# Attention heads: negation and weight scaling move from VectorE to ScalarE

## Chip, cores and metric

One core of one Trainium2 chip. The time is the device time in microseconds (us) of one execution; lower is better. The engines are TensorE (PE in the profile, with PEld for its weight loads), VectorE (DVE), ScalarE (ACT), GpSimd (POOL) and the queue of SyncE (SP), which here issues only the loads of the weights.

## The reference, cut to what matters

A network of three blocks of layers on 256 tokens of width 1024, all in float32: a first layer with a mixer of forgetting attention and an S5 scan, a second with an mLSTM mixer, and a hybrid layer with sparse attention, HGRN2 and retention. Behind each mixer stands a hierarchical mixture of experts. Three of the mixers have eight heads whose weights are computed alike. The first, cut:

```python
def one_block(args):                      # forgetting attention, one block of 128 queries
    qb, cb, i = args
    s = jnp.einsum('bhqd,bhkd->bhqk', qb, kh).astype(jnp.float32) * scale
    s = s + cb[..., :, None] - c[..., None, :]
    s = jnp.where(mask, s, -jnp.inf)
    p = jax.nn.softmax(s, axis=-1).astype(vh.dtype)
    return jnp.einsum('bhqk,bhkd->bhqd', p, vh)
```

The third is a softmax over the 64 keys that an index picks. In the second (mLSTM) the exponentials of the decays are multiplied by the scores, and the row is divided by the larger of the absolute value of its sum and exp(-max).

## The kernel before

Each engine has one program, a list of phases in a fixed order; the engines meet through semaphores alone. `Steps` (called `s` or `net.ac`, `net.dv`, `net.po`) lets an engine wait for each of its own instructions before the next. TensorE's results go to eight PSUM banks; `take` waits till a bank is written and `free` gives it back. The weights come through a ring of 12 slots of 1 MB, filled in a fixed order; a slot is loaded again as soon as the products that read it have been done.

The class `Heads` holds the work of eight heads for three phases: `Fox` (forgetting attention, heads of 64), `Mlstm` and `Indexed` (sparse attention, both heads of 128). A head has scores of 256 queries by 256 keys below the diagonal: a block of 128x128 and one of 128x256, side by side as 384 columns. For each head:

- TensorE: `scores(h)` (L523 and a product that adds a bias, L693, L1055 or L1512); `turn_p(g)`, which waits for `p_ready` and transposes three blocks of weights (L533); `head_out(g)` (L541, L543).
- VectorE: `head_max(h)` adds mask and row term (L564, or L560), takes the maxima of the rows (L568), negates them (L571) and tells `max_ready`. `head_scale(g)` waits for `exp_ready`, for mLSTM multiplies by the scores (L582) and forms the denominator (L586, L587), then takes the reciprocal (L588 or L590), scales the two blocks by it (L593) and tells `p_ready`.
- ScalarE, `scalar_heads`, in turn h: the exponentials of head h (L605, for mLSTM also L608), then the copy of the transposed weights of head h-1 out of PSUM (L613), the output of head h-2 (L689, L1051 or L1507), and what the phase puts beside it. At the end of turn 7 it calls `after_exps`: four Gelus in Fox (L848), a Sigmoid of 1536 columns in Mlstm (L1125), nothing in Indexed.

The order of the work around the heads is written out by hand. In `Fox` VectorE alternates between the S5 scan and the heads: two tiles of the scan (`scan_tile`, L978 to L987), then `head_max(h)` and `head_scale(h-1)`. GpSimd turns each scanned tile by two products (L993). TensorE reads the turned tile (L717 to L720), and then computes the input of the tile two further on (L704). After every second tile it does `turn_p`, `head_out` and `scores`. The last lines of TensorE's loop and what follows are

```python
        self.turn_p(pe, HEADS - 1)
        self.head_out(pe, HEADS - 2)
        us = [net.use_unit(pe) for _ in range(2)]
        banks = {}
        pe.wait_ge(self.s("out_kept"), self.base("out_kept") + HEADS - 2)
```

and then the products that mix the heads (L794). VectorE ends its loop with `y_keep(3)` and `head_scale(7)`. In `Mlstm` and `Indexed` `tensor_heads` runs, in each turn g: a piece of another product (`beside`: L1105, L1423), `turn_p(g)`, `head_out(g-1)`, `scores(g+2)`.

Of the kernel before, what the change touches and what calls it, by code (L numbers as in the profile page):

```python
# [12 lines left out]
ACT = mybir.ActivationFunctionType  # L13
# [4 lines left out]
P = 128  # L18
# [456 lines left out]
class Heads:  # L475
# [78 lines left out]
    def head_max(self, dve, h):  # L554
        T, s = self.net.T, self.net.dv
        sm, hs = self.sm[h % 2], self.hs[:, h % 2, :]
        key = (self.tag, "L" if self.mlstm else "S", h)
        t = T.take(dve, key)
        if self.head_row(h, 0) is None:
            s(dve.tensor_tensor(sm, t[:, 0:TRI], self.mask, ALU.add))  # L560
        else:
            for i in range(NT):
                a, n = i * P, (i + 1) * P
                s(dve.scalar_tensor_tensor(sm[:, a:a + n], t[:, a:a + n], self.head_row(h, i),  # L564
                                           self.mask[:, a:a + n], ALU.add, ALU.add))
        T.free(dve, key)
        for i in range(NT):
            s(dve.tensor_reduce(hs[:, i:i + 1], sm[:, i * P:i * P + (i + 1) * P], AX, ALU.max))  # L568
        if self.mlstm:
            s(dve.tensor_tensor(hs[:, 0:2], hs[:, 0:2], self.F_rows[:, :, h], ALU.max))  # L570
        s(dve.tensor_scalar(hs[:, 2:4], hs[:, 0:2], -1.0, None, ALU.mult))  # L571
        dve.sem_inc(self.s("max_ready"), 1)

    def head_scale(self, dve, g):
        T, s = self.net.T, self.net.dv
        p, hs = self.p[g % 3], self.hs[:, g % 2, :]
        dve.wait_ge(self.s("exp_ready"), self.base("exp_ready") + g + 1)
        if self.mlstm:
            t = T.take(dve, (self.tag, "S", g))
            for i in range(NT):  # L580
                a, n = i * P, (i + 1) * P
                s(dve.tensor_tensor_reduce(p[:, a:a + n], p[:, a:a + n], t[:, a:a + n], 1.0, 0.0, ALU.mult,  # L582
                                           ALU.add, hs[:, 4 + i:5 + i]))
            T.free(dve, (self.tag, "S", g))

            s(dve.scalar_tensor_tensor(hs[:, 6:8], hs[:, 4:6], -1.0, hs[:, 4:6], ALU.mult, ALU.max))  # L586
            s(dve.tensor_tensor(hs[:, 6:8], hs[:, 6:8], hs[:, 8:10], ALU.max))  # L587
            s(dve.reciprocal(hs[:, 10:12], hs[:, 6:8]))  # L588
        else:
            s(dve.reciprocal(hs[:, 10:12], hs[:, 4:6]))  # L590
        for i in range(NT):
            a, n = i * P, (i + 1) * P
            s(dve.tensor_scalar(p[:, a:a + n], p[:, a:a + n], hs[:, 10 + i:11 + i], None, ALU.mult))  # L593
        dve.sem_inc(self.s("p_ready"), 1)

    def scalar_heads(self, act):
        net, T, s = self.net, self.net.T, self.net.ac
        for h in range(HEADS + 2):
            if h < HEADS:
                act.wait_ge(self.s("max_ready"), self.base("max_ready") + h + 1)  # L600
                hs = self.hs[:, h % 2, :]
                for i in range(NT):
                    a, n = i * P, (i + 1) * P
                    kw = {} if self.mlstm else {"accum_out": hs[:, 4 + i:5 + i]}
# [4 lines left out]
                act.sem_inc(self.s("exp_ready"), 1)  # L609
            if 1 <= h <= HEADS:  # L610
                g = h - 1
                t = T.take(act, (self.tag, "PT", g))
                s(act.activation(self.pT[g % 2], t[:, 0:TRI], ACT.Copy))  # L613
                T.free(act, (self.tag, "PT", g))
# [11 lines left out]
                self.after_exps(act)  # L626


HEAD_COUNTS = {w: HEADS for w in ("max_ready", "exp_ready", "p_ready", "pT_ready", "out_kept")}
GATE_COUNTS = {"gate_ready": 2 * NT}  # L630


# [1586 lines left out]
class Mixture(Phase):  # L2219
# [3 lines left out]
    def __init__(self, net, n):  # L2223
# [18 lines left out]
        for what, per in self.in_tile.items():  # L2242
            if what[:5] not in ("ready", "freed"):
                counts[what] = 1 + pairs * per
            counts["over_" + what] = 1 + pairs * OVER * per
        self.shared = {"moe": counts}
        a = Arena(net.scratch)

# [729 lines left out]
```

## Time and profile before

| | |
|---|---|
| time, median of 3 runs | 2064.83 us (2064.13 to 2068.94) |
| the profiled execution | 2066.57 us, of which the span shows 2064.7 |
| PE busy | 1850.5 us, 90% |
| PEld busy | 960.8 us, 47% |
| DVE busy | 585.6 us, 28% |
| ACT busy | 335.5 us, 16% |
| POOL busy | 187.1 us, 9% |

The span reaches from the first to the last instruction of the profile; all times in rows are microseconds from its start, those of single forms (minimum/median/maximum) nanoseconds. "L593" is line 593 of the kernel before. A row of the timeline gives start, duration, engine, line, instruction, tile written and tile read, and the number of instructions merged in it; in brackets, how long the engine had idled before and what released it. A DVEq or ACTq there is the engine's queue giving a semaphore. A row of windows gives the stretch, its length, then busy time and number of instructions of PE, PEld, DVE, ACT and POOL, the clock granted to TensorE (1.00 is its full clock), the share of time in which the DMA engines were busy, and GB/s.

### The profile page before, as it was taken

What the parts mean: (1) busy time and instruction counts of PE and PEld (TensorE: products, weight loads), DVE (VectorE), ACT (ScalarE), POOL (GpSimd) and SP (SyncE); (2) the same over time, 40 slices, a digit from 0 to 9 for tenths busy, and PEclk for the clock granted to TensorE, in tenths of its full rate; (3) what the DMA queues carried; (4) which work ended last, traced back from release to release, by engine and by line L of the source; (5) the groups of instructions that cost most, each with busy time, mean ns of one, the idle gap of its engine ahead of it and who ended that gap; (6) DMA issues with size and microseconds to landing.
All of it is one profiled execution on the core that took longest, in us unless ns stands there. A gap on an engine that the chain in (4) does not pass through costs nothing.

```text
span 2064.7 us, 21142 instructions
## 1 busy us (share of the span) xinstructions
PE 1850.5 (90%) x6900; PEld 960.8 (47%) x6901; DVE 585.6 (28%) x1284; ACT 335.5 (16%) x608; POOL 187.1 (9%) x329
## 2 busy tenths in 40 slices
PE   7989789898896896999999999999987999888886
PEld 5544323375663332865676558444433333333332
DVE  8584500278534003133156213001022000000002
ACT  1112211111222111003133100102012111011101
POOL 0131122100001121000000000000000111011100
PEclk9887899998897998999999999999998999999999
DMA  8100569937331796342431434333263999999996
GB/s 313 61 1 2 244 228 391 378 144 292 156 123 63 320 380 278 123 163 82 173 133 41 153 153 163 146 140 130 82 263 137 422 422 422 422 422 422 422 422 250
DMA packets 70426, 468.88 MB, mean 227 GB/s; under 512 B 7832, under 2 KB 12096, under 8 KB 15056
## 3 DMA queue, kind: packets, MB, share of 16 engines
q1 hardware_dynamic: 66000, 457.56, 55.0%
q10 hardware_dynamic: 4352, 10.35, 1.5%
q8 instruction: 44, 0.72, 0.1%
q14 instruction: 30, 0.25, 0.0%
HBM read 466.82 MB, written 1.06 MB: 227 GB/s over the span
## 4 chain that ended last, share of the span: by engine, by line
PE 67%; DMA 14%; DVE 12%; issue 3%; ACT 2%; POOL 1%; ACTq 1%; PEldq 0%; SPq 0%; DVEq 0%; PEld 0%; POOLq 0%
PE bank L238 18%; DMA ring_sb<-stream 14%; PE bank L251 12%; PE bank L2433 11%; PE bank L1423 4%; PE bank L2449 4%; PE bank L2473 3%; PE bank L2330 2%; DVE scratch_sb L1163 2%; PE bank L794 1%; PE bank L1698 1%; DVE scratch_sb L1225 1%; PE bank L261 1%; PE bank L2309 1%; DVE scratch_sb L987 1%
## 5 line engine op out<-in xcount | busy, mean ns | idle before, releaser
L2433 PE MATMUL bank<-ring_sb,scratch_sb 128*64 128x512 f32 x1536 | 352.4, 608 | 66.8 <-DMA ring_sb<-stream 28.8
L251 PE MATMUL bank<-xT_sb,ring_sb 128*128 128x256 f32 x1280 | 281.6, 382 | 14.3 <-DMA ring_sb<-stream 14.3
L251 PEld LDWEIGHTS bank<-xT_sb,ring_sb 128*128 128x128 f32 x1280 | 244.8, 192 | 49.9 <-issue 16.4
L2433 PEld LDWEIGHTS bank<-ring_sb,scratch_sb 128*64 128x64 f32 x1536 | 118.5, 139 | 300.6 <-issue 300.5
L238 PE MATMUL bank<-ring_sb,xT_sb 128*128 128x512 f32 x480 | 209.8, 599 | 0.0
L2473 PE MATMUL bank<-ring_sb,scratch_sb 128*64 128x512 f32 x768 | 171.9, 596 | 10.5 <-ACT scratch_sb L2694 10.5
L238 PE MATMUL bank<-ring_sb,scratch_sb 128*128 128x512 f32 x384 | 167.7, 598 | 6.1 <-ACTq L2062 3.6
L238 PEld LDWEIGHTS bank<-ring_sb,xT_sb 128*128 128x128 f32 x480 | 92.1, 192 | 114.2 <-issue 114.1
L2594 DVE TENSOR_TENSOR scratch_sb<-scratch_sb,bank 128x256 f32<-128x256 f32 (+1 forms) x32 | 17.7, 554 | 432.9 <-PE bank L2433 278.0
L238 PEld LDWEIGHTS bank<-ring_sb,scratch_sb 128*128 128x128 f32 x384 | 73.1, 191 | 98.1 <-issue 90.3
L2449 PE MATMUL bank<-scratch_sb 128*128 128x512 f32 x256 | 118.4, 605 | 0.0
L2694 ACT ACTIVATE scratch_sb<-bank 128x256 f32<-128x256 f32 (+1 forms) x96 | 45.4, 490 | 400.2 <-PE bank L2457 254.4
L2599 DVE COPY scratch_sb<-bank 128x512 f32<-128x512 f32 x32 | 22.1, 691 | 300.2 <-PE bank L2473 300.2
L2473 PEld LDWEIGHTS bank<-ring_sb,scratch_sb 128*64 128x64 f32 x768 | 59.3, 137 | 101.3 <-issue 101.3
L2635 POOL COPY scratch_sb<-scratch_sb 128x512 f32 x64 | 37.2, 611 | 591.7 <-PEq L2352 591.7
L1423 PE MATMUL bank<-ring_sb,xT_sb 128*128 128x512 f32 x192 | 84.5, 592 | 0.0
L2449 PEld LDWEIGHTS bank<-scratch_sb 128*128 128x128 f32 x256 | 46.0, 189 | 71.9 <-issue 71.9
L2642 POOL TENSOR_SCALAR scratch_sb<-iota_sb,scratch_sb 128x64 f32<-128x64 f32 x128 | 71.9, 582 | 0.2
L2330 PE MATMUL bank<-scratch_sb 128*128 128x512 f32 x96 | 46.6, 645 | 10.9 <-DVEq L2540 10.8
L1423 PEld LDWEIGHTS bank<-ring_sb,xT_sb 128*128 128x128 f32 x192 | 36.3, 190 | 42.0 <-issue 41.6
L993 POOL TENSOR_TENSOR ring_sb<-scratch_sb 128x512 f32<-128x512 f32 x32 | 40.5, 1265 | 138.7 <-DVEq L988 137.4
L2697 ACT ACTIVATE scratch_sb<-bank 128x256 f32<-128x256 f32 (+1 forms) x32 | 15.7, 491 | 226.1 <-PE bank L2433 226.1
(386 smaller groups left out, 1636.5 us busy)
## 6 DMA issues: line engine op xcount, KB each, us to landing
ring_sb<-stream SPq DMA_DIRECT2D x432, 1024.0 KB, 9.7
rows_sb<-rows ACTq DMA_DIRECT2D x12, 512.0 KB, 4.5
xT_sb<-xT SPq DMA_DIRECT2D x1, 1024.0 KB, 5.7
x_sb<-x SPq DMA_DIRECT2D x1, 1024.0 KB, 18.8
scratch_sb<-bias_by_distance ACTq DMA_DIRECT2D x1, 1024.0 KB, 5.4
out<-x_sb ACTq DMA_DIRECT2D x2, 512.0 KB, 2.6
scratch_sb<-decay ACTq DMA_DIRECT2D x1, 768.0 KB, 5.3
small_sb<-small SPq DMA_DIRECT2D x1, 640.0 KB, 13.4
```

What stands on the lines that cost most here:

```text
L238: mm = pe.matmul(t[:, :], actT[:, k, i * P:(i + 1) * P], w[:, k % 4, :], start=k == 0, stop=k == kt - 1)
L251: mm = pe.matmul(t[:, m * SEQ:(m + 1) * SEQ], w[:, k % 4, n0:n0 + P], actT[:, k, :], start=k == 0, stop=k == kt - 1)
L993: tt = lambda o, a, b, op: net.po(pool.tensor_tensor(o, a, b, op))
L1163: net.dv(dve.scalar_tensor_tensor(part, w[:, k, :], c, part, ALU.mult, ALU.add))
L1423: mm = pe.matmul(self.gate_bank[:, :], net.xT[:, kk, i * P:(i + 1) * P], w[:, k, :], start=kk == 0, stop=kk == KT - 1)
L2330: mm = pe.matmul(t[:, :], self.src[:, i, k * P:(k + 1) * P], self.pick[i], start=i == 0, stop=i == 1)
L2433: mm = pe.matmul(t[e * TILE:(e + 1) * TILE, :], self.xs[e][:, kk, :], ws[e][:, k, :], start=kk == 0, stop=kk == KT - 1, skip_group_check=True)
L2449: pe.matmul(T.bank[2 * i + c][:, :], self.scatter[:, i * P:(i + 1) * P], self.y[:, c * 512:(c + 1) * 512], start=False, stop=False, skip_g ...
L2473: mm = pe.matmul(T.bank[6 + c][e * TILE:(e + 1) * TILE, :], self.hidT[:, ff, e * TILE:(e + 1) * TILE], ws[e][:, f, c * 512:(c + 1) * 512], ...
L2635: pool.tensor_copy(self.xs[e], self.xg[:, :, bass.ds(at[e] + tile * TILE, TILE)])\
L2642: pool.tensor_scalar(self.weigh[:, i, e * TILE:(e + 1) * TILE], self.net.iota[:, tile * TILE:(tile + 1) * TILE], self.of_pair[:, 0, i, e:e ...
L2694: act.activation(out, src, ACT.Copy).then_inc(self.tile_sem(f"freed{b}", over), 1)
```

## The change

`head_max` no longer negates the maxima: ScalarE does so, with a Copy scaled by -1, before the exponentials of the head. `head_scale` ends after the reciprocal and tells a new semaphore, `inverse_ready`. ScalarE waits for it in its turn for the next head, behind that head's exponentials, scales the two blocks of weights with two Copies whose scale is the reciprocal, and tells `p_ready` itself. A semaphore that counts GpSimd's turns in the expert mixture, `weigh_free`, is shared by its three phases instead of being three.

```diff
@@ head_max
-        s(dve.tensor_scalar(hs[:, 2:4], hs[:, 0:2], -1.0, None, ALU.mult))
         dve.sem_inc(self.s("max_ready"), 1)
@@ head_scale
             s(dve.reciprocal(hs[:, 10:12], hs[:, 4:6]))
-        for i in range(NT):
-            a, n = i * P, (i + 1) * P
-            s(dve.tensor_scalar(p[:, a:a + n], p[:, a:a + n], hs[:, 10 + i:11 + i], None, ALU.mult))
-        dve.sem_inc(self.s("p_ready"), 1)
+        dve.sem_inc(self.s("inverse_ready"), 1)
@@ scalar_heads
                 hs = self.hs[:, h % 2, :]
+                s(act.activation(hs[:, 2:4], hs[:, 0:2], ACT.Copy, scale=-1.0))
                 for i in range(NT):
...
             if 1 <= h <= HEADS:
                 g = h - 1
+                act.wait_ge(self.s("inverse_ready"), self.base("inverse_ready") + g + 1)
+                for i in range(NT):
+                    p = self.p[g % 3][:, i * P:i * P + (i + 1) * P]
+                    s(act.activation(p, p, ACT.Copy, scale=self.hs[:, g % 2, 10 + i:11 + i]))
+                act.sem_inc(self.s("p_ready"), 1)
                 t = T.take(act, (self.tag, "PT", g))
@@
-HEAD_COUNTS = {w: HEADS for w in ("max_ready", "exp_ready", "p_ready", "pT_ready", "out_kept")}
+HEAD_COUNTS = {w: HEADS for w in ("max_ready", "exp_ready", "inverse_ready", "p_ready", "pT_ready", "out_kept")}
@@ Mixture
+        counts["weigh_free"] = pairs * (1 + OVER)
```

## Rows read from the trace of the kernel before

**Rows 1.** Windows: the heads of Fox, Mlstm and Indexed, and the stretch behind Fox.
```profile
core 0: us, PE busy (x) PEld busy (x) DVE busy (x) ACT busy (x) POOL busy (x), PEclk, DMA share, GB/s
89.70:184.60 94.90, 82.87 (x262) 39.21 (x262) 78.85 (x145) 12.56 (x40) 35.41 (x28) 0.75 0.00 1
537.00:596.20 59.20, 56.12 (x247) 43.97 (x247) 31.86 (x123) 20.52 (x45) 0.00 (x0) 0.89 0.21 83
935.00:982.20 47.20, 46.50 (x185) 29.17 (x186) 17.89 (x56) 19.26 (x53) 0.00 (x0) 1.00 0.25 93
184.60:220.30 35.70, 34.54 (x104) 18.40 (x104) 4.91 (x10) 8.20 (x15) 0.00 (x0) 1.00 0.40 160
```

**Rows 2.** Timeline, VectorE in one head of Fox.
```profile
100.44 0.83 DVE L571 TENSOR_SCALAR ring_sb<-ring_sb 128x2 f32<-128x2 f32 x1
...
101.62 0.68 DVE L593 TENSOR_SCALAR ring_sb<-ring_sb 128x128 f32<-128x128 f32 x2
```

**Rows 3.** Timeline, GpSimd at the same time.
```profile
98.64 2.61 POOL L993 TENSOR_TENSOR ring_sb<-scratch_sb 128x512 f32<-128x512 f32 x2 [2.33 <-DVEq L988]
```

**Rows 4.** Single lines: durations in ns (minimum/median/maximum), first and last start.
```profile
L571 DVE TENSOR_SCALAR scratch_sb<-scratch_sb x16: 168/168/170, 539.8 to 973.8; 128x2 f32<-128x2 f32 x16
...
L590 DVE RECIPROCAL ring_sb<-ring_sb x8: 165/166/166, 101.4 to 184.6; 128x2 f32<-128x2 f32 x8
```

**Rows 5.** Timeline of Fox: inputs of tiles on TensorE, starts of tiles on VectorE.
```profile
124.83 2.07 PE L704 MATMUL bank<-scratch_sb 32*128 32x256 f32 x4
...
143.18 1.18 PE L704 MATMUL bank<-scratch_sb 32*128 32x256 f32 x4
...
128.05 0.69 DVE L978 TENSOR_TENSOR scratch_sb<-bank,scratch_sb 128x512 f32<-128x512 f32 x1
...
145.24 0.69 DVE L978 TENSOR_TENSOR scratch_sb<-bank,scratch_sb 128x512 f32<-128x512 f32 x1
...
168.50 0.69 DVE L978 TENSOR_TENSOR scratch_sb<-bank,scratch_sb 128x512 f32<-128x512 f32 x1 [1.90 <-PE bank L704]
```

**Rows 6.** Timeline, the end of Fox's heads on TensorE and ScalarE.
```profile
185.54 0.55 PE L533 MATMUL bank<-ident_sb,ring_sb 128*128 128x128 f32 x3 [0.23 <-DVEq L594]
...
185.90 1.28 ACT L848 ACT_TABLE_LOAD   x1 [0.17 <-ACT scratch_sb L689]
187.20 2.02 ACT L848 ACTIVATE scratch_sb<-scratch_sb 128x256 f32<-128x256 f32 x4
```

**Rows 7.** Timeline and the chain that ended last: products after idleness.
```profile
209.64 13.97 PE L794 MATMUL bank<-ring_sb,scratch_sb 128*128 128x512 f32 x32 [0.93 <-DVEq L959]
...
248.07 12.35 PE L2330 MATMUL bank<-scratch_sb 128*128 128x512 f32 x23 [4.08 <-DVEq L2540]
...
248.07 16.22 PE bank L2330 x32
```

**Rows 8.** Waits of TensorE in Mlstm (us, times, longest) and timeline of two turns.
```profile
PE bank L533 <- DVEq L594: 2.0, 4, 0.6
...
558.04 0.94 ACT L605 ACTIVATE scratch_sb<-scratch_sb 128x128 f32<-128x128 f32 x2 [1.90 <-DVEq L572]
559.01 0.20 ACT L608 ACTIVATE scratch_sb<-scratch_sb 128x2 f32<-128x2 f32 x1
559.51 0.17 DVE L588 RECIPROCAL scratch_sb<-scratch_sb 128x2 f32<-128x2 f32 x1
560.50 0.55 PE L533 MATMUL bank<-ident_sb,scratch_sb 128*128 128x128 f32 x3 [0.44 <-DVEq L594]
...
592.58 1.48 ACT L1125 ACTIVATE scratch_sb<-scratch_sb 128x1536 f32<-128x1536 f32 x1
593.97 0.49 PE L533 MATMUL bank<-ident_sb,scratch_sb 128*128 128x128 f32 x3
```

**Rows 9.** Timeline, one turn of Indexed.
```profile
946.40 0.19 ACT L605 ACTIVATION_READ_ACCUMULATOR scratch_sb<-scratch_sb 128x1 f32 x1
946.96 0.49 PE L533 MATMUL bank<-ident_sb,scratch_sb 128*128 128x128 f32 x3
```

## The prediction, made before the changed kernel was run

> **What bounds the kernel now.** I read first the page (TensorE is busy 90% of the span, ScalarE 16%), then the three stretches in which the head code runs and the one behind the first of them, as windows [rows 1]. The three are bounded differently, and the same edit is worth something else in each.
>
> In the first stretch (Fox) TensorE is busy 82.9 of 94.9 us, at a mean granted clock of 0.75; VectorE is busy 78.9 and has little room, because it runs the scans too. Between two heads lie two scan tiles; the chain there goes mostly through VectorE and changes over to TensorE where VectorE has to wait for an input tile. In the second (Mlstm) VectorE idles while TensorE is busy 56.1 of 59.2 us; the small rest is waiting for scaled weights. In the third (Indexed) TensorE is busy 46.5 of 47.2 us at full clock: no transposition waits there at all. After Fox comes a stretch in which TensorE is practically always busy, 34.5 of 35.7 us.
>
> **What the change takes from VectorE.** Per head three instructions. In Fox the negation L571 lasts 0.83 us and the two scalings L593 0.68; with a gap of 0.03 ahead of each (VectorE waits for its own last write) 0.86 and 0.71 go [rows 2], together 1.57 per head. The handovers between engines stay. L571 handles two columns, and yet takes 0.83 here; it ends at 101.27, as GpSimd's pair of products does (98.64 + 2.61 = 101.25) [rows 2, 3], and where GpSimd is silent it takes 0.17 [rows 4]. So most of its price is waiting for GpSimd. The question is whether the reciprocal, now in its place beside GpSimd, will wait instead. The eight in Fox take 0.17 each [rows 4], but each of them followed L571 and so ran after GpSimd's end. If it waits till 101.27 it ends 0.32 sooner than now (101.59, for it follows L571), which makes 1.03 per head instead of 1.57. I take the first; the second costs 0.2 us in the sum (below).
>
> The Trainium skill ("SBUF — State Buffer", section "Who interferes with whom") says that a VectorE instruction with at most one SBUF input outside the two-port modes never contends with GpSimd, and that tensor_scalar does; it doesn't list reciprocal among those that take the shared pair. By that the wait vanishes and the 1.57 hold; by the other reading it would be 1.03.
>
> **How much of it Fox keeps.** The loop has seven such heads (the first head lies before the tiles, the last scaling behind them): at most 7 x 1.57 = 11.0 us, at least nothing. What is kept depends on how early TensorE has the next input tile ready. Tile 8 starts on VectorE at 128.05; its input is done at 124.83 + 2.07 = 126.90, so 1.1 can be gained. Tile 11 starts at 145.24 with an input done at 143.18 + 1.18 = 144.36: 0.8 after 0.07 for the handover. Tile 14 waits for its input for 1.90 already: 0 [rows 5]. These three stand for the loop; mean 0.63, times seven: **-4.4 us**. With 1.03 per head they are 1.0, 0.8 and 0: -4.2. TensorE's clock is at the lower of its two levels (1.2 and 2.4 GHz) for half of this stretch, since 0.75 is the mean of 0.5 and 1 [rows 1], and the slack is as small as that because of it.
>
> **What it adds behind Fox.** ScalarE's order is the point. Its turn 7 does the exponentials, the scaling and copy of head 6, keeps an output, and then `after_exps`: a table load from 185.90 and four Gelus to 187.20 + 2.02 = 189.22. Only turn 8 scales head 7. Before, VectorE scaled it and the transposition started at 185.54 [rows 6]. After: 189.22 + 0.03 + 0.94 for the two scalings (priced below) + 0.11 = 190.30. **+4.8 us**, and nothing hides them: behind `turn_p(7)` on TensorE stand `head_out(6)` and all of the mixing products. Most of them need nothing of head 7, but they come later in the same queue. The whole rest of the kernel waits for them.
>
> A TensorE that has idled so long starts again at the low clock. The nearest row: after 4.08 us idle, 32 products of 128x512 take 16.22 us; 32 of the same shape take 13.97 after an idle of 0.93 [rows 7]. **+2.3 us** (0 to 3.4, if the low clock held for twice as long a part of it).
>
> **Mlstm.** ScalarE scales 128x128 and 128x256. The nearest form is the pair of exponentials without accumulator, with one column as operand each, in and out of SBUF: 0.94 from start to end [rows 8]; the bounds are 0.34 (two of the smallest instructions, 0.17) and 1.41 (half as much again), and I take 0.94, since shapes and engine are the same. For the negation, the 128x2 exponential L608: 0.20 [rows 8], against 0.17 on VectorE [rows 4]. TensorE waits here for VectorE's p_ready four times [rows 8]. In the turn around 560 us VectorE's reciprocal L588 ends at 559.68; without the negation (0.17 and a gap of 0.03) at 559.48. ScalarE's exponentials shift by 0.03 (0.20 for 0.17), so its L608 ends at 559.24, sooner. It therefore starts scaling about 0.10 behind the reciprocal, at 559.58 (0.94 long), and is through at 560.52; 0.10 later, at 560.62, the transposition starts instead of at 560.50. That is 0.12, four times, 0.5. The last head is again behind `after_exps`: the Sigmoid ends at 592.58 + 1.48 = 594.06, plus 0.03, 0.94 and 0.11 makes 595.14 instead of 593.97: 1.2 [rows 8]. **+1.7 us**. With 0.34 for the pair the four waits of 2.0 us in all [rows 8] would nearly vanish and the last be 0.6: -1.2; with 1.41 all five are 0.47 longer: +4.1. VectorE's lighter work gives nothing back: it waits for TensorE's scores in each turn.
>
> **Indexed.** No wait now, but a short cover. In a turn the exponentials with their accumulators end at 946.40 + 0.19 = 946.59, and 0.03 later with the negation on ScalarE. Only behind them comes the scaling of the head before: 946.62 + 0.03 + 0.94 = 947.59, and 0.10 to TensorE makes 947.69. TensorE starts that transposition at 946.96 [rows 9]. So its cover is gone and 0.73 are bare, in each of the heads 0 to 6; the last head has no exponentials before it and no `after_exps`, and stays covered. 7 x 0.73 = **+5.1 us** (0.9 with 0.34 for the pair, 8.4 with 1.41). Queued behind the waiting transposition are head_out, the scores for the head after the next and the gate products. The Trainium skill ("ScalarE: Activation LUTs", section "Rules for kernel authors") says to use VectorE, not ScalarE, for a multiplication. Here the rows of 0.94 on ScalarE [rows 8] against 0.68 on VectorE [rows 2] agree; by that difference alone, 0.26, Indexed would lose 7 x 0.26 = 1.8 at most; by the queueing behind the exponentials it loses 5.1.
>
> Nothing waits for `weigh_free`; making three semaphores one costs nothing. The weights' stream gives nothing back either: its loads are released by TensorE's products, so they move with them.
>
> **Sum.** -4.4 + 4.8 + 2.3 + 1.7 + 5.1 = +9.5 us. Against the profiled execution's own 2066.6 us this makes 2076.1; that execution lies 1.7 above the median of 2064.8, so for a median I predict 2074.
>
> **Rivals.**
> *TensorE's clock stays up in Fox* (the other side). With 12 us of idleness in Fox partly closed, the granted clock may rise from 0.75, the input tiles come sooner, and more of the 11.0 us is kept. For it: the input tile at 143.18 takes 1.2, the one at 124.83 2.1 us [rows 5]. Against: the low stretches also come where TensorE was busy throughout. All kept makes -11.0 + 13.9 = +2.9, 2067.7. It decides from 7.7 us kept (1.1 per head): from there on the result is within 0.3% (6.2 us) of before. To become faster by over 0.3% Fox's whole gain would not do, even with the 2.3 us gone: chance small.
> *The clock falls in the later stages.* In Indexed TensorE was at full clock throughout [rows 1]; now it idles 0.73 in each 6.5 us. For it: Mlstm, with waits of 0.4 to 0.6 per turn, shows 0.89 [rows 1]. Against: 0.89 with a wait in half of the turns is still mostly full clock. At the low level work takes twice as long; if 16 us of the two stages' work fell to it, which is a sixth of their length, it would make +8, 2082.
> *The scaled copies reload ScalarE's tables.* Each load 1.28 us [rows 6], once or more per head: over 30. Against: the copies L613 already stand between the exponentials of two heads, and the turn around 560 us shows no load. I give it 1%.
> *The wait after Gelu is hidden*, if scaling of head 7 got in before `after_exps`. The program's order excludes it; if a wait for y_kept kept ScalarE even longer, the cost grows instead. Without the 4.8 and 2.3: +2.3, 2067. 3%.
>
> **Chances and range.** The sum as forecast 55% (its own range 2070 to 2079), clock up in Fox 20%, clock down later 20%, the rest 5%. The lower bound takes in the whole of Fox's gain, 2067.5; the upper the low stretches, 2083. This leaves 1 in 10 above and less than 1 in 10 below. About 0.3% (6.2 us) is what a measurement of this kernel can tell from no change. The forecast case lies above it in all but its lowest part; the Fox case mostly within it: slower 0.75, same 0.21, faster 0.04.
>
> **What the changed profile would show.** Right: in Fox L571 and L593 are missing on VectorE, L590 lasts 0.17 beside GpSimd's L993, and the tiles' stretch is 3 to 6 us shorter; behind it TensorE idles some 5 us before the transposition of head 7, released by ScalarE, with a lower clock in the products after it; Mlstm's transpositions wait 0.5 to 0.6, the last over 1; Indexed shows seven waits of 0.7 where there were none. Wrong: L590 of 0.8 (the wait moved); a Fox stretch shorter by 8 or more; no wait in Indexed, if the scalings take well under 0.4; table loads among the heads.

## The result

The changed kernel takes 2072.93 us (median of 15 runs, 2067.39 to 2081.41), the kernel before 2064.03 in the same session (15 runs, 2061.30 to 2068.94). The ratio is 1.005, with a 95% interval of 1.0038 to 1.0062: 8 to 13 us slower. The forecast was 2074, range 2067.5 to 2083, slower by over 0.3% with 0.75. The profiled execution of the changed kernel is one of its longer ones: 2079.95 us, a span of 2077.1. So the spans of the two profiles lie 12.4 apart where the medians lie 8.9 apart, and one question of this study is where the difference between executions of one kernel comes from.

Each stage is measured here between two first instructions on TensorE, read from the timelines ("TP6" and "TP7" are the transpositions of heads 6 and 7).

| stage (us) | before | after | difference |
|---|---|---|---|
| Fox: first scores to TP6 | 104.39 | 99.55 | -4.84 |
| Fox: TP6 to TP7 | 1.82 | 6.40 | +4.58 |
| Fox: TP7 to the product behind the mixing (L251) | 16.10 | 18.48 | +2.38 |
| Mlstm: first scores to TP7 | 56.30 | 56.56 | +0.26 |
| Indexed: first scores to output | 46.45 | 54.80 | +8.35 |
| all the rest | 1839.64 | 1841.31 | +1.67 |
| span | 2064.7 | 2077.1 | +12.4 |

Of the rest, +2.04 lie in the recurrent and retention stages behind Indexed (498.4 and 500.4 us), which the change doesn't touch; over the twelve kernels of experiments 1 to 8, whose program is the same there, this stretch came out between 495.4 and 501.7 us. So 2.04 is no more than the spread between executions.

The windows of the changed kernel, same stretches as [rows 1] moved along with the code: Fox's tiles, the stretch behind them, Mlstm, Indexed.

```profile
89.00:179.20 90.20, 82.55 (x267) 40.09 (x266) 65.52 (x124) 20.58 (x61) 35.45 (x28) 0.76 0.00 1
179.20:221.00 41.80, 35.81 (x102) 18.86 (x101) 4.28 (x7) 8.86 (x17) 0.00 (x0) 0.92 0.32 129
536.00:600.00 64.00, 59.30 (x263) 46.33 (x264) 26.70 (x105) 31.86 (x72) 0.00 (x0) 0.90 0.29 116
936.00:992.00 56.00, 49.56 (x184) 28.94 (x183) 11.44 (x32) 27.83 (x76) 0.00 (x0) 0.97 0.21 77
```

In Fox TensorE has the same 82.6 us of work in a shorter stretch, and VectorE went from 78.9 to 65.5. Behind Fox and in Indexed TensorE idles 6.0 and 6.4 us where it idled 1.2 and 0.7 [rows 1], and its clock is no longer 1.00.

**Fox.** The timeline of one head on VectorE and GpSimd in the changed kernel, against [rows 2, 3]:

```profile
100.50 0.74 DVE L568 TENSOR_REDUCE ring_sb<-ring_sb 128x1 f32<-128x128 f32 x2
101.38 0.17 DVE L589 RECIPROCAL ring_sb<-ring_sb 128x2 f32<-128x2 f32 x1
101.97 0.69 DVE L980 TENSOR_TENSOR scratch_sb<-bank,scratch_sb 128x512 f32<-128x512 f32 x1 [0.42 <-PE bank L706]
...
99.47 2.61 POOL L995 TENSOR_TENSOR ring_sb<-scratch_sb 128x512 f32<-128x512 f32 x2 [2.33 <-DVEq L990]
```

The reciprocal takes 0.17 in the middle of GpSimd's pair (99.47 to 102.08): it doesn't wait. Right behind it VectorE waits for TensorE's input tile. The view of waits gives the sum of such waits in 79 to 200 us, where before it was 8.0 in two:

```profile
DVE scratch_sb L980 <- PE bank L706: 18.7, 8, 7.4
```

So VectorE has 13.5 us less work in the loop (80.1 and 66.5 in the windows of experiment 4), and its waits for an input tile grew by 10.7. The end of Fox's heads, TensorE and then ScalarE, against [rows 6]:

```profile
178.33 0.55 PE L533 MATMUL bank<-ident_sb,ring_sb 128*128 128x128 f32 x3
...
184.73 0.90 PE L533 MATMUL bank<-ident_sb,ring_sb 128*128 128x128 f32 x3 [5.06 <-ACTq L613]
...
187.03 9.34 PE L796 MATMUL bank<-ring_sb,scratch_sb 128*128 128x512 f32 x18
...
180.26 1.28 ACT L850 ACT_TABLE_LOAD   x1 [0.17 <-ACT scratch_sb L691]
181.55 2.02 ACT L850 ACTIVATE scratch_sb<-scratch_sb 128x256 f32<-128x256 f32 x4
183.69 0.94 ACT L612 ACTIVATE ring_sb<-ring_sb 128x128 f32<-128x128 f32 x2
```

Head 7's weights are scaled behind the table load and the Gelus, TensorE stands idle for 5.06 us, and then runs at the low clock for a while: the transposition takes 0.90 for 0.55 and the 18 products 9.34 where they took 7.99 before.

**Mlstm.** Waits of TensorE (us, times, longest), against [rows 8]:

```profile
PE bank L533 <- ACTq L613: 3.3, 5, 1.1
```

Four of 0.55, and one of 1.10, behind the Sigmoid.

**Indexed.** Waits of TensorE for scaled weights, none before, then the first turn on ScalarE, before and after, and the turns on TensorE:

```profile
PE bank L533 <- ACTq L613: 5.5, 6, 2.2
```

```profile
935.57 1.28 ACT L605 ACT_TABLE_LOAD   x1 [0.17 <-ACT scratch_sb L1596]
938.99 0.40 ACT L605 ACTIVATE scratch_sb<-scratch_sb 128x128 f32<-128x128 f32 x1 [2.14 <-DVEq L572]
```

```profile
940.97 0.20 ACT L598 ACTIVATE scratch_sb<-scratch_sb 128x2 f32<-128x2 f32 x1 [3.40 <-DVEq L571]
941.19 1.28 ACT L602 ACT_TABLE_LOAD   x1
942.48 0.40 ACT L602 ACTIVATE scratch_sb<-scratch_sb 128x128 f32<-128x128 f32 x1
...
945.21 0.94 ACT L612 ACTIVATE scratch_sb<-scratch_sb 128x128 f32<-128x128 f32 x2
```

```profile
946.25 0.55 PE L533 MATMUL bank<-ident_sb,scratch_sb 128*128 128x128 f32 x3 [2.19 <-ACTq L613]
...
948.32 4.91 PE L1425 MATMUL bank<-ring_sb,xT_sb 128*128 128x512 f32 x8
953.07 0.49 PE L533 MATMUL bank<-ident_sb,scratch_sb 128*128 128x128 f32 x3
...
955.37 3.60 PE L1425 MATMUL bank<-ring_sb,xT_sb 128*128 128x512 f32 x8
959.62 0.55 PE L533 MATMUL bank<-ident_sb,scratch_sb 128*128 128x128 f32 x3 [0.66 <-ACTq L613]
...
960.66 0.39 PE L523 MATMUL bank<-scratch_sb 128*128 128x128 f32 x2
```

The same turn on TensorE before, and the third turn's exponentials and scaling on ScalarE now:

```profile
954.98 3.60 PE L1423 MATMUL bank<-ring_sb,xT_sb 128*128 128x512 f32 x8
958.41 0.49 PE L533 MATMUL bank<-ident_sb,scratch_sb 128*128 128x128 f32 x3
...
959.39 0.39 PE L523 MATMUL bank<-scratch_sb 128*128 128x128 f32 x2
```

```profile
958.28 0.19 ACT L602 ACTIVATION_READ_ACCUMULATOR scratch_sb<-scratch_sb 128x1 f32 x1
958.58 0.94 ACT L612 ACTIVATE scratch_sb<-scratch_sb 128x128 f32<-128x128 f32 x2
```

Two things stand here that the prediction hadn't. The load of the exponential's table comes behind the first negation. Before, it began at 935.57, while ScalarE waited for the first maxima. Now ScalarE's first instruction is the negation, which itself needs the maxima, and the load starts only behind it: 1.28 us on the path. (The load moved behind the negation in Fox and Mlstm too, from 79.3 to 83.4 and from 527.4 to 542.0.) And behind the first wait of 2.19 eight products take 4.91 instead of 3.60. From the third head on each turn shows a wait of 0.66, and lasts 6.61 us (959.62 to 966.23) instead of 5.73: 0.88 more. The profile counts a wait from the modelled end of the products before it (955.37 + 3.60 = 958.97). Without a wait the transposition starts 0.17 ahead of that end (954.98 + 3.60 = 958.58 against 958.41), which a wait takes away as well, and behind the wait the next scores come 1.04 after the transposition's start instead of 0.98: 0.66 + 0.17 + 0.06 = 0.89. The cost comes back in every turn because the turn closes on itself: the scores of head h+2 stand behind the transposition of head h, and the transposition of head h+1 needs the scaling that ScalarE does behind the exponentials of head h+2.

### The profile page after: what moved, and what is told of

Its sections match the earlier page's. It is cut to its first block, busy times and chain, and to the rows that moved or that the text cites. A ratio compares the mean times of both kernels' runs of the same rounds, so it can differ in the third digit from the quotient of the medians.

```text
span 2077.1 us, 21166 instructions
## 1 busy us (share of the span) xinstructions
PE 1852.6 (89%) x6900; PEld 960.2 (46%) x6901; DVE 558.7 (27%) x1212; ACT 362.2 (17%) x680; POOL 186.8 (9%) x329
## 4 chain that ended last, share of the span: by engine, by line
PE 67%; DMA 14%; DVE 11%; issue 3%; ACT 3%; POOL 1%; ACTq 1%; PEldq 0%; SPq 0%; DVEq 0%; PEld 0%; POOLq 0%
PE bank L238 18%; DMA ring_sb<-stream 14%; PE bank L251 12%; PE bank L2436 11%; PE bank L2452 4%; PE bank L2476 3%; PE bank L1425 3%; PE bank L2333 2%; DVE scratch_sb L1165 2%; PE bank L796 1%; PE bank L1700 1%; DVE scratch_sb L1227 1%; PE bank L261 1%; PE bank L523 1%; PE bank L2312 1%
## 5 line engine op out<-in xcount | busy, mean ns | idle before, releaser
L251 PE MATMUL bank<-xT_sb,ring_sb 128*128 128x256 f32 x1280 | 280.8, 382 | 14.5 <-DMA ring_sb<-stream 14.5
L251 PEld LDWEIGHTS bank<-xT_sb,ring_sb 128*128 128x128 f32 x1280 | 244.3, 191 | 49.9 <-issue 16.6
L2476 PE MATMUL bank<-ring_sb,scratch_sb 128*64 128x512 f32 x768 | 171.9, 596 | 10.5 <-ACT scratch_sb L2697 10.5
L238 PEld LDWEIGHTS bank<-ring_sb,xT_sb 128*128 128x128 f32 x480 | 92.2, 192 | 114.3 <-issue 114.2
L2597 DVE TENSOR_TENSOR scratch_sb<-scratch_sb,bank 128x256 f32<-128x256 f32 (+1 forms) x32 | 17.7, 554 | 434.3 <-PE bank L2436 277.8
L2700 ACT ACTIVATE scratch_sb<-bank 128x256 f32<-128x256 f32 (+1 forms) x32 | 15.7, 491 | 224.9 <-PE bank L2436 224.9
## 6 DMA issues: line engine op xcount, KB each, us to landing
small_sb<-small SPq DMA_DIRECT2D x1, 640.0 KB, 13.6
```

The source lines that it names most:

```text
L238: mm = pe.matmul(t[:, :], actT[:, k, i * P:(i + 1) * P], w[:, k % 4, :], start=k == 0, stop=k == kt - 1)
L251: mm = pe.matmul(t[:, m * SEQ:(m + 1) * SEQ], w[:, k % 4, n0:n0 + P], actT[:, k, :], start=k == 0, stop=k == kt - 1)
L2476: mm = pe.matmul(T.bank[6 + c][e * TILE:(e + 1) * TILE, :], self.hidT[:, ff, e * TILE:(e + 1) * TILE], ws[e][:, f, c * 512:(c + 1) * 512], ...
```

## The experiments

**1. Which phase costs what: Fox alone, Indexed alone.** The same edit under a switch for each phase; elsewhere VectorE negates and scales as before.

```diff
@@ head_max
+        if not self.by_act:
+            s(dve.tensor_scalar(hs[:, 2:4], hs[:, 0:2], -1.0, None, ALU.mult))
@@ scalar_heads
+                if self.by_act:
+                    s(act.activation(hs[:, 2:4], hs[:, 0:2], ACT.Copy, scale=-1.0))
...
@@ class of the phase
+    by_act = True
```

> Fox as changed (both moves, head 7 scaled behind the Gelus), Mlstm and Indexed as before. Theory A (ScalarE's order of work makes the loss: Gelus before head 7, exponentials before every scaling in Indexed): about -4.8 in Fox's loop, +4.6 before the last transposition, +2.3 for the low clock behind it, so +2 us against before, 2066. Theory B (ScalarE is just slower at these small instructions, 0.26 us per head, and order is no matter): -4.8 + 8 x 0.26, about -3 us. Theory C (the 9 us are luck of TensorE's clock, no stage owns them): within 2 us of the changed kernel, about 2073.

Measured: 2069.84 us (12 runs, 2057.14 to 2074.26) against 2064.19, ratio 1.0019 (1.0004 to 1.0034). Its profile, an execution of 2062.86, has 93.39 us to TP6, 6.40 from there to TP7, 18.22 behind it. The wait and the products behind it are as in the whole change; the loop is 6 us shorter than in the whole change, though the code of the loop is the same. The interval, 0.8 to 7.0 us slower, holds Theory A's +2, and neither B's -3 nor C's 2073.

> Only Indexed as changed, Fox and Mlstm as before. Theory A: Indexed is 8 us longer (2.2 before the first transposition, five waits of 0.66 that cost 0.88 each, some low clock), so about 2072. Theory B: 8 x 0.26 = +2 us. Theory C: as far from the changed kernel as from before.

Measured: 2074.23 us (5 runs, 2069.98 to 2076.23), ratio 1.0051 (1.0038 to 1.0064). Indexed takes 54.85, the waits of TensorE are once more 5.5 us in 6, longest 2.2. So the 8.4 us of Indexed are its own, and nothing of Fox or Mlstm is needed for them; B's +2 lies outside the interval. By the ratios Fox (+3.9) and Indexed (+10.5) make 14 where the whole change makes 10.3; the three intervals, each some 3 us to either side, allow both.

**2. Head 7 ahead of `after_exps`, in all phases.** ScalarE does the same work, but scales head 7 right behind its exponentials and the turn's copies. `weigh_by_act(act, g)` is the wait for `inverse_ready`, the two Copies and `p_ready` of the change, as a method.

```diff
@@ class Heads
+    early = True
@@ scalar_heads
             if 1 <= h <= HEADS:
                 g = h - 1
...
+                if g < HEADS - 1 or not self.early:
+                    self.weigh_by_act(act, g)
...
             if h == HEADS - 1:
+                if self.early:
+                    self.weigh_by_act(act, h)
                 self.after_exps(act)
```

> The change in all three phases, but ScalarE scales head 7 before after_exps (Gelus, Sigmoid). Theory A: the wait of 5.1 us behind Fox and the low clock after it vanish, and 1.1 in Mlstm: 7 to 8 us less than the changed kernel, so 2065 to 2066. The Gelus come 1 us later, which nothing waits for. Theory B: no difference from the changed kernel. Rival D (the wait is only passed on: TensorE waits for the Gelus before the gate product instead): 2 us less at most.

Measured: 2074.69 us (8 runs, 2064.17 to 2078.60), ratio 1.0043 (1.0024 to 1.0063). In its profile TP6 to TP7 is 2.98 and the stretch behind it 16.10, with full clock: 5.8 us less than in the changed kernel. TensorE's wait there:

```profile
PE bank L534 <- ACTq L599: 1.6, 1, 1.6
```

In Mlstm the gain only moved: TP7 comes earlier, but from there to the mixing products it is 3.20 instead of 2.07, since now head 7's copy of the transposed weights stands behind the Sigmoid. The median missed the expected 2065 to 2066, and the timed ratio, with its interval of 4 us to either side, doesn't tell this kernel from the changed one (1.005). Its eight executions lie at 2064 to 2067 and at 2072 to 2079, and the profiled one is of the first group. The pair of kernels in experiment 4 shows the 5.8 in time.

**3. The table load ahead of the heads.** One exponential of a single column ahead of each phase's heads.

```diff
@@ scalar_heads
+        s(act.activation(self.hs[:, 0, 12:13], net.ones[:, 0:1], ACT.Exp))
         for h in range(HEADS + 2):
```

> The changed kernel with one dummy exponential of one column ahead of each phase's heads, so that ScalarE's table is loaded before it waits for the first maxima and not behind its first negation. If the load of 1.28 us on the path makes part of the 2.19 us wait of the first transposition in Indexed, that wait falls to about 0.9 and Indexed is 1.3 shorter (more, if the low stretch behind the long wait goes too: up to 3); in all 1 to 3 us less than the changed kernel. If the load was hidden, no difference beyond 0.2 us for the dummy.

Measured: 2074.83 us (6 runs, 2065.82 to 2080.32), ratio 1.0055 (1.0037 to 1.0073). ScalarE, and TensorE's waits in Indexed:

```profile
926.63 1.28 ACT L594 ACT_TABLE_LOAD   x1 [0.17 <-ACT scratch_sb L1599]
927.92 0.20 ACT L594 ACTIVATE scratch_sb<-ones_sb 128x1 f32<-128x1 f32 x1
929.92 0.20 ACT L599 ACTIVATE scratch_sb<-scratch_sb 128x2 f32<-128x2 f32 x1 [1.79 <-DVEq L571]
```

```profile
PE bank L533 <- ACTq L614: 5.0, 7, 1.0
```

The load is hidden again (ScalarE waits 1.79 behind it), Indexed takes 52.83: 1.97 less, which is the load and the slow products behind the long wait. What is left, 52.83 - 46.45 = 6.4, is seven waits, 0.91 each in the mean. (The view has one wait of 1.02 and six of 0.66 or 0.67.) That settles Indexed in the traces: 2.0 for the table, 6.4 for the order. 2 us are too little for the timed ratio. Mlstm keeps its length, 56.50 against 56.56: the load is on the path in Indexed, not there.

**4. What makes the executions of one kernel differ: Fox alone with head 7 early, traced twice.** Experiments 1 and 2 in one: `by_act` in Fox only, head 7 ahead of the Gelus.

> Fox alone as changed (negation and scaling on ScalarE), but head 7 is scaled ahead of the four Gelus; Mlstm and Indexed as before. Theory A (the loss behind Fox is ScalarE's order, the gain in the loop is VectorE's relief): from head 6's transposition to head 7's 3.0 us as with head 7 early in all phases (6.4 behind the Gelus), then 16.1 to the gated product as before (18.2 with the low clock); the loop up to 5 us or more shorter than before's 104.4, at TensorE's usual clock; Mlstm and Indexed at before's lengths. Sum against before: -5 + 1.2 = about -4, 2060. Theory B (ScalarE is merely slower at the work, wherever it stands): the wait behind Fox stays near 6 and the sum stays near before or above. Theory C (the loop's length is set by TensorE's clock, not by VectorE's relief): the loop is anywhere between 93 and 104 and the times spread over 10 us or more, with a median within 0.2% of before.

> The same kernel as Fox alone with head 7 early, for a second trace of it: its times fell into two groups, 2055 to 2061 and 2066 to 2071, and the first trace showed one of the first (loop 93.4 us). If the loop's length makes the groups, a time of the second group comes with a loop near 100 to 104; if the groups are made later, the loop is 93.4 again and the 10 us lie in stages that are the same in both kernels (the stretches behind the gathers).

Measured: 2063.58 us (12 runs, 2055.00 to 2070.66), ratio 0.9992 (0.9976 to 1.0008); the second time 2057.98 (8 runs, 2052.74 to 2071.39), ratio 0.9978 (0.9960 to 0.9997). Against Fox alone with its wait behind the Gelus (1.0019) this is 5.6 and 8.5 us less (with the intervals of both, some 1 to 10 and 3.5 to 13.5): here the timed runs show what the order costs. Against before, the first ratio is no change, and its twelve times spread over 15.7 us. That is what Theory C had said, while the stages are as A had said: both causes are at work. The two profiled executions took 2059.00 and 2071.39. Their windows from Fox's first scores to TP6, first and second:

```profile
79.28:172.67 93.39, 83.79 (x287) 40.87 (x287) 68.58 (x126) 22.98 (x66) 35.43 (x28) 0.82 0.00 1
```

```profile
78.11:180.91 102.80, 92.17 (x286) 43.86 (x286) 69.27 (x126) 22.86 (x66) 35.40 (x28) 0.74 0.00 1
```

VectorE's, ScalarE's and GpSimd's busy times are the same within 0.7 us; TensorE's are 83.8 and 92.2, at a granted clock of 0.82 and 0.74. The loop is 9.4 us longer, of the 12.4 between the two executions. A further 1.6 lies behind TP7 (17.74 for 16.10), at a clock of 0.90 for 1.00. Up to 50 us behind the first scores the two lose about the same; then come 9 us, first and second execution, in which the one has the full clock and the other the low one:

```profile
129.28:138.28 9.00, 8.46 (x38) 4.39 (x37) 7.24 (x16) 3.09 (x9) 4.63 (x4) 1.00 0.00 0
```

```profile
128.11:137.11 9.00, 9.00 (x23) 4.09 (x21) 5.05 (x11) 3.08 (x9) 3.35 (x3) 0.50 0.00 0
```

The same program did 38 matrix products in the one and 23 in the other. So in this pair the longer time is the lower clock in Fox; that it is so for all the times of the longer group is not shown.

The same window of the kernels whose Fox is as before: before itself, experiment 1's Indexed alone, experiment 7:

```profile
79.33:183.72 104.39, 92.36 (x287) 43.67 (x287) 80.06 (x148) 14.89 (x44) 35.41 (x28) 0.74 0.00 1
```

```profile
77.73:177.45 99.72, 86.80 (x286) 41.60 (x287) 79.99 (x148) 14.88 (x44) 35.43 (x28) 0.79 0.00 1
```

```profile
78.30:181.42 103.12, 89.43 (x286) 42.61 (x287) 79.88 (x148) 14.95 (x44) 35.41 (x28) 0.77 0.00 1
```

And of the changed kernel, in the profile shown above (its time 2079.95):

```profile
78.78:178.33 99.55, 91.90 (x287) 44.39 (x287) 66.54 (x126) 22.87 (x66) 35.45 (x28) 0.74 0.00 1
```

All ten traces with Fox as changed (experiments 1 to 4, 6 and 8, and the changed kernel twice): 99.55 and 102.88, 102.80 at a clock of 0.74, 99.36 at 0.76, 93.39, 93.43, 93.39 and 93.34 at 0.82, 93.36 at 0.84, 90.29 at 0.89; mean 96.2. The three as before: mean 102.4. At a clock of 0.74 the change shortens the loop by 104.4 - 101.7 = 2.7 us (one trace against three, which differ by 3.3 among themselves). The other seven with the change are shorter than every loop as before. No loop as before shows a clock above 0.79, so what the change is worth at 0.82 isn't measured, and whether VectorE's lighter work helps the clock up or chance does, four loops against ten don't tell (with experiment 5, at 0.74, as the fourth). The times speak for a part of it: Fox relieved, one kernel's executions spread over 15.7 to 19.6 us (experiments 4 and 8), before's over 5.6 to 10.4 in the five sessions. What sets the clock of one execution isn't in these traces; that stays open.

**5. The negation alone, in Fox.** All scaling stays on VectorE, all of Mlstm and Indexed too.

```diff
@@ head_max
-        s(dve.tensor_scalar(hs[:, 2:4], hs[:, 0:2], -1.0, None, ALU.mult))
+        if not self.by_act:
+            s(dve.tensor_scalar(hs[:, 2:4], hs[:, 0:2], -1.0, None, ALU.mult))
@@ scalar_heads
+                if self.by_act:
+                    s(act.activation(hs[:, 2:4], hs[:, 0:2], ACT.Copy, scale=-1.0))
...
@@ class Fox
+    by_act = True
```

> Before, with only the negation in Fox moved to ScalarE; VectorE scales everywhere as before. Asks what the 0.86 of the negation beside GpSimd was. If it was a wait for GpSimd's products that any instruction of that kind would have, the first scaling L593 behind the reciprocal takes it over (0.5 to 0.6 us instead of 0.2 to 0.3) and the loop gains some 0.3 per head, 2 us at most. If the wait is only the negation's, all 0.86 go and the loop is 3 to 4 us shorter than before at the same clock. No wait behind the Gelus in either (1.8 from head 6 to head 7); total 2060 to 2064. If the loop's length is the clock's, it may fall anywhere between 93 and 104.

Measured: 2063.60 us (11 runs, 2058.63 to 2068.34), ratio 1.0000 (0.9991 to 1.0009). VectorE and GpSimd in one head:

```profile
98.36 0.17 DVE L592 RECIPROCAL ring_sb<-ring_sb 128x2 f32<-128x2 f32 x1
98.67 0.85 DVE L596 TENSOR_SCALAR ring_sb<-ring_sb 128x128 f32<-128x128 f32 x2
...
96.44 2.61 POOL L999 TENSOR_TENSOR ring_sb<-scratch_sb 128x512 f32<-128x512 f32 x2 [2.32 <-DVEq L994]
```

The reciprocal runs through; the pair of scalings behind it takes 0.85 instead of 0.68 [rows 2] which is 0.17 more, beside GpSimd, whose products end at 99.05. Over the loop VectorE's busy time falls from 80.06 to 74.95, by 5.1, and the loop at the same clock of 0.74 from 104.39 to 103.40, by 1.0. That is one trace each, and loops at 0.74 differ by 3.3 with one and the same code: it fits that little is kept of what leaves VectorE while TensorE's clock is low, and doesn't show it.

**6. Is ScalarE too slow, or only in the wrong order? Each head scaled in its own turn.** Head 7 early and the table first as in experiments 2 and 3; besides, VectorE takes each head's reciprocal in that head's turn and ScalarE scales right behind its exponentials, ahead of the next head's. `own_turn` is False in Fox. First in Mlstm and Indexed, then in Indexed alone.

```diff
@@ vector_heads
-        for h in range(HEADS + 1):
-            if h < HEADS:
-                self.head_max(dve, h)
-            if h >= 1:
-                self.head_scale(dve, h - 1)
+        for h in range(HEADS):
+            self.head_max(dve, h)
+            self.head_scale(dve, h)
@@ scalar_heads
                 act.sem_inc(self.s("exp_ready"), 1)
+                if self.own_turn:
+                    self.weigh_by_act(act, h)
```

> The change, with ScalarE's order altered and nothing else of its work: in Mlstm and Indexed VectorE takes the reciprocal of a head in that head's own turn and ScalarE scales it right behind its exponentials, in Fox head 7 is scaled ahead of the Gelus, and one small exponential ahead of each phase's heads loads the table early. Theory A (what costs is what the scalings are queued behind): Indexed 46.5 to 47.5 from scores to output instead of 54.8, Mlstm's waits of 0.55 gone (54.5 to 56 to the last transposition), Fox's wait 3.0 and 16.1 behind it; total at or below before, 2056 to 2064. Theory B (each scaling pair costs 0.26 us more on ScalarE than on VectorE, wherever it stands): Indexed stays 2 us or more above before's 46.5, Mlstm no better, total about 2068.

> The change with all of its work left on ScalarE, ordered by phase: Fox and Mlstm as changed but head 7 scaled ahead of the Gelus and of the Sigmoid, Indexed with each head scaled in its own turn on both engines, a small exponential ahead of each phase to load the table. Theory A (what costs is what the scalings are queued behind): Indexed 46.3 us from scores to output as where the own turn was tried in both phases, Mlstm 55 to 56.5 to its last transposition instead of the 59.3 that the own turn cost there, Fox's wait 3.0; median 2061.7 - 3 = about 2058.5, 2056 to 2062, at or below before. Theory B (ScalarE is slower at the work wherever it stands): 2064 or more.

Measured: both phases 2061.73 us (12 runs, 2057.81 to 2071.57), ratio 0.9997 (0.9983 to 1.0010); Indexed alone 2060.45 (12 runs, 2054.28 to 2070.03), ratio 0.9988 (0.9968 to 1.0008). In both, Indexed takes 46.30, as long as with all the work on VectorE, and no transposition waits. The second kernel's trace agrees with that of experiment 2 within 0.15 us at every stage up to Indexed's first scores (924.34 and 924.21) and differs there: 46.30 for 54.81. So the whole 8.35 of Indexed were order, the place of the table load among it. "ScalarE is slower at it" is refuted for Indexed by the traces: with the same order and the scaling on VectorE (experiment 7) the stage takes the same 46.30. The timed runs of the second kernel alone don't exclude Theory B's 2064, since their interval reaches 1.0008.

In Mlstm the same order is wrong: 59.27 us instead of 55 to 56.5. TensorE's waits there:

```profile
PE bank L524 <- ACTq L111: 4.0, 2, 2.0
PE bank L1117 <- ACTq L111: 1.2, 1, 1.2
```

These are the scores and the gate's products waiting for a bank. The denominator in Mlstm goes through VectorE (L580 and what follows), and ScalarE, which stands waiting for it (13.6 us in eight waits), copies results and frees the banks later. That this delay makes the 3 us is read from the waits and not tested. My expectation for Mlstm was wrong.

**7. The same order with VectorE scaling: the kernel before with each head in its own turn.** Only the first part of the diff of experiment 6.

> Before, with all of its work on VectorE, but in Mlstm and Indexed each head's reciprocal and scalings stand in that head's own turn instead of behind the next head's maxima. Theory A (in Mlstm before, the transposition's wait of 0.4 to 0.5 comes from VectorE's order, the scaling queued behind the next head's maxima, whose scores come late): the four waits vanish, Mlstm 1.5 to 3 us shorter (54 to 55), Indexed unchanged at 46.5, total 2061 to 2062.5. Rival: VectorE now stands waiting for ScalarE's exponentials in each turn, the next head's maxima come later and with them its exponentials; then Mlstm is as long as before or longer and Indexed gets waits, total 2064 to 2070.

Measured: 2061.04 us (11 runs, 2056.52 to 2064.07), ratio 0.9981 (0.9972 to 0.9989). Mlstm takes 51.64 instead of 56.30 (or the 55.5 that six traces of the order as before have in the mean), Indexed 46.30. I had expected 54 to 55 for Mlstm: the gain is more than the 2.0 us of waits that went. Of the waits in Mlstm only this is left; those for scaled weights [rows 8] are gone:

```profile
PE bank L523 <- ACTq L111: 1.0, 2, 0.5
```

**8. The two parts that paid, together.** Fox as in experiment 4, Mlstm and Indexed as in experiment 7.

> The two parts that paid, together: Fox with negation and scaling on ScalarE and head 7 scaled ahead of the Gelus; Mlstm and Indexed on VectorE with each head scaled in its own turn. Theory A (the parts lie in separate stretches and add up): Mlstm's 51.6 us to its last transposition, Fox 93 to 100 us and a wait of 3.0; median 2064.6 - 3.5 - 1 = about 2060, at best 2057. Rival (what Fox gains is given back by a lower clock later, and the parts do not add): 2061 to 2064, no better than the own turn on VectorE alone.

Measured: 2059.49 us (12 runs, 2047.78 to 2067.40), ratio 0.9966 (0.9946 to 0.9986): 3 to 11 us faster than the kernel before. Mlstm 51.48, Fox's loop 99.36 and 2.99 to TP7. It beats both kernels; whether it also beats experiment 7 the intervals don't settle.

**9. The changed kernel once more, for a second trace.**

> The changed kernel for a second trace. What belongs to the change must be the same in both: 6.4 us before head 7's transposition in Fox and 18.5 behind it, the first wait of 2.2 and five of 0.66 in Indexed, 54.8 us there. What is chance of the clock may differ: Fox's loop (99.6 in the first trace, anything from 90 to 104 here) and the stretches behind the gathers.

Measured: 2070.64 us (4 runs, 2067.13 to 2077.23), ratio 1.0027 (1.0012 to 1.0041), profiled at 2077.23. TP6 to TP7 6.65, behind it 18.03, Indexed 54.81 with the same waits of 5.5 us in 6: all that belongs to the change is there again. Fox's loop is 102.88 this time.

## Why the prediction was right

The time came out within the predicted range and 1.1 us from the forecast. Its terms, one by one; where several traces have the stage, their mean stands.

- **Fox's loop, -4.4.** In the pair of profiles -4.84, over three and ten traces -6.2. The timed runs say less: by their ratios Fox alone costs 3.9, and 4.6 + 2.4 of that are the wait and the clock behind it, which leaves -3.1 for the loop. With head 7 early Fox's own net is -1.7 and -4.5 by the two ratios; with the 1.2 that its wait of 3.0 costs over 1.8, the loop gains 2.9 to 5.7. So -4.4 lies within what was measured, and what was measured is a mean over unlike executions, which the prediction did not say. Three tiles of one execution stood for it; that they came so close is in part luck.
- **The reciprocal doesn't wait, 1.57 per head.** Right: 0.17 in the middle of GpSimd's products. By the Trainium skill ("SBUF — State Buffer", section "Who interferes with whom") tensor_scalar can take the port pair shared with GpSimd, and the page doesn't name the reciprocal; the traces agree: beside GpSimd the negation took 0.83 instead of 0.17 and the pair of scalings 0.85 instead of 0.68, the reciprocal 0.17 as ever.
- **The wait behind the Gelus, +4.8.** 4.58, and in the changed kernel's second trace 6.65 - 1.82 = 4.83; 4.6 over four traces of each order. Experiments 2 and 4 take most of it away by order alone.
- **The low clock behind it, +2.3.** 2.38 in the pair; 17.86 to 18.48 in the four traces with the long wait, 2.05 over 16.10 in the mean. The size was right and the cause is not settled: with only 3.0 to 3.2 between TP6 and TP7 (a wait of 1.65) the stretch was 16.10 in three traces, but 17.7 to 17.8 in three others, and in the four with VectorE scaling always 16.10. So much of it can come without the long wait. The upper bound of 3.4 was worked out wrongly, too: twice 2.25 is 4.5.
- **Mlstm, +1.7.** Six traces of Mlstm with VectorE's order as before have a mean of 55.5 (54.8 to 56.3), the three of the changed order 56.4: +0.9. The waits are as predicted (four of 0.55; the last over 1), but the trace of before, at 56.30, had a stretch at the low clock around 570 us that the changed one lacks, and the term was worked out against it.
- **Indexed, +5.1.** Measured +8.35: this is the term that was mis-sized, in two ways. A delay of 0.73 per head was forecast, and each head from the third on costs 0.88. The 0.15 are a gap of 0.11 between the last accumulator and the first scaling (958.47 to 958.58) where 0.03 was taken, the 0.06 by which the next scores come later behind a wait, and 0.01 in the exponentials. The first head, with the table loaded early, waits 1.02; the seven make 6.4 in place of 5.1. The other 2.0 are the table load behind the first negation, with the slow products that follow its long wait. The prediction read the table loads only as a danger between heads and priced the negation as 0.20 of ScalarE; it did not ask what ScalarE had been doing in the time ahead of the first exponential.

Sum of the measured terms, each a mean over the traces that have the stage: -6.2 + 4.6 + 2.0 + 0.9 + 8.4 = 9.7. With the loop by the timed runs (-2.9 to -5.7) in place of -6.2 it is 10.2 to 13.0. Both fit the ratio's 10.3 (8 to 13). That the forecast's 9.5 came so close is partly luck: it had Indexed 3.3 too small, and the loop, the wait, the low clock and Mlstm together up to 3.1 too large. The mechanisms stood as forecast; the parts did not have the sizes that their sum suggests.

The rivals: "TensorE's clock stays up in Fox" was given as a case of 2 in 10. It is no alternative for the kernel but happens from execution to execution: six of the ten traces with Fox relieved have a clock of 0.82 or more there, and a loop of 90 to 93 us. Against the one loop of before that the prediction had read (104.4) these six are some 11 or more shorter, and would each have met its sign of being wrong, "shorter by 8 or more". "The clock falls in the later stages": Indexed went from 1.00 to 0.97, by one stretch only. Its price of +8 fits 16 us spent at the low clock; 16 us of work that takes twice as long, as it was put, would be +16. Table reloads between heads: none.

## What to carry to other kernels

Work that moves to another engine takes that engine's place in the queue: read what stands ahead of it there and what the consumer's queue holds behind it. Here all of the loss in Indexed and most of the wait behind Fox went away with the work left on ScalarE and only the order changed, and the kernel before gained 0.2% from order alone. The order that is best depends on the phase: a head scaled in its own turn by ScalarE helped Indexed and hurt Mlstm. Look too at the first instruction of a phase: a table load is only hidden if the instruction that needs it is next in the queue while the engine waits. Where the granted clock of a loop differs from execution to execution, take the gain from timed runs or several traces; one pair of profiles here (104.4, 103.1 or 99.7 before against 90.3 to 102.9 after) could have said anything from a loss of 3 to a gain of 14 us.

## What the runs showed of the hardware

A table load goes just ahead of the first instruction that needs the new table, and a Copy queued before that holds it back: 941.19 behind the negation, 926.63 with an exponential put first. The Trainium skill ("ScalarE: Activation LUTs", section "What happens when an `exp` ACTIVATE runs") places the load right before the ACTIVATE; the trace agrees, and it shows the price of that place, 1.28 us.

A wait of TensorE that the profile gives as 0.66 makes a turn longer by 0.88. It is counted from the modelled end of the products before it, 0.17 behind the place where the next instruction starts when nothing waits, and the transpositions behind it take 0.55 instead of 0.49.

The granted clock in one and the same stretch differed from execution to execution: 0.82 and 0.74 in Fox in two executions of one kernel, whose loops took 93.39 and 102.80 us, and 0.74 to 0.89 over ten traces whose Fox loops have the same instructions.
